# One decoder block on eight cores: which weight loads take the six passing slots, and one more step between an attention score and its turned probabilities

### What is the reference?

```
xn  = rms_norm(x, pre_mix_g);  proj = xn @ w_in              # split into 14 pieces
oa  = hgrn2(qa, fa, ia)        # gated linear recurrence, 8 heads of 128
oa  = head_norm(oa) * a_norm_g * silu(ga);  ya = oa @ w_proj_a
ob  = g0*o_cmp + g1*o_slc + g2*o_win   # sparse attention, 16 heads of 64, 4 key heads
yb  = ob @ w_proj_b
mix = (sigmoid(merge_a)*ya + sigmoid(merge_b)*yb) @ w_out
h   = x + rms_norm(mix, post_mix_g)
ff  = (silu(hn @ w_gate) * (hn @ w_up)) @ w_down,  hn = rms_norm(h, pre_ffn_g)
out = h + rms_norm(ff, post_ffn_g)
```

### What does the change do?

The six passing slots leave the list of those that (X,0) hands over and stand at the end of `slot_at`; they are first written when (X,0) is done, as before. The loads from ("pa2", 2) on, numbers 210 to 215, take them, one each, and no other load does. `retired_by` goes. A group that is handed over now enters the ring when the unit that last used the ring's front slot is not older than the group's reader. GpSimd waits for the units of the first two and of the next two of those six loads. `TURN_LAG` and `VALUE_LAG` are 3 and 5, and the list of places begins one unit earlier, at (mb1,5).

Which unit a load waits for, by the ring's plan:

| loads | before | after |
|---|---|---|
| up to 184 | as after | as before |
| 185 to 189 | (X,0) | (X,0) |
| 190 to 195 | (X,0) | the unit 30 places back, 160 to 165 |
| 196 to 209 | the unit 36 places back | the unit 30 places back |
| 210 to 215 | the unit 36 places back | (X,0) |
| 216 to 220 | the unit 36 places back | the unit 36 places back |
| 221 to 225 | the unit 30 places back | the unit 36 places back |
| 226 to 229 | (I,15), number 195 | the unit 36 places back |
| 230 to 249 | the unit 34 places back | (I,15), or the unit 36 to 40 places back |
| from 250 | the unit 34 places back | the unit 34 places back |

```diff
-TURN_LAG, VALUE_LAG = 2, 4
+TURN_LAG, VALUE_LAG = 3, 5
 STEPS = 2 * PAIRS

 STEP_AT = {place: n for n, place in enumerate(
-    [("mb1", 6), ("mb1", 7)] + [(b, q) for b in AFTER_ROUNDS for q in range(8)] + [("X", 0), ("X", 0, 1)])}
+    [("mb1", 5), ("mb1", 6), ("mb1", 7)] + [(b, q) for b in AFTER_ROUNDS for q in range(8)] + [("X", 0), ("X", 0, 1)])}
...
 HEADS_FREE, Y_FREE = ("X", 0), ("I", 15)
+FIRST_PASSING = ("pa2", 2)
...
-                               (HEADS_FREE, [Z_AT + kb for kb in (28, 32, 36, 40, 52, 56)] + [121] + [Z_AT + kb for kb in (44, 48, 68, 72)]),
+                               (HEADS_FREE, [121] + [Z_AT + kb for kb in (44, 48, 68, 72)]),
                                (Y_FREE, [0, 4, 8, 112])):
...
-        retired_by = {slot_at.index(Z_AT + kb): AT[s] for kb, s in (
-            (28, ("pa2", 0)), (32, ("pa2", 0)), (36, ("o0", 0)), (40, ("o0", 0)), (52, ("o0", 0)), (56, ("o0", 0)))}
+        passing = [len(slot_at) + n for n in range(6)]
+        slot_at += [Z_AT + kb for kb in (28, 32, 36, 40, 52, 56)]
...
         freed_by = {r: reader for reader, slots in handed_back.items() for r in slots}
+        freed_by.update({r: AT[HEADS_FREE] for r in passing})
         for u in range(len(STREAM)):
-            for reader in [v for v in handed_back if v <= u - len(ring)]:
+            for reader in [v for v in handed_back if v <= last.get(ring[0], -1)]:
                 ring = handed_back.pop(reader) + ring
-            r = ring.pop(0)
-            if u + len(ring) < retired_by.get(r, len(STREAM)):
+            if 0 <= u - AT[FIRST_PASSING] < len(passing):
+                r = passing[u - AT[FIRST_PASSING]]
+            else:
+                r = ring.pop(0)
                 ring.append(r)
...
-            gp_slots, xr_slots = list(retired_by)[0:2], list(retired_by)[2:4]
-            wait_unit(pool, max(last[r] for r in gp_slots))
+            wait_unit(pool, AT[FIRST_PASSING] + 1)
             pool.dma_start(GP[0:1], g_post).then_inc(gp_in, 16)
-            wait_unit(pool, max(last[r] for r in xr_slots))
+            wait_unit(pool, AT[FIRST_PASSING] + 3)
             pool.dma_start(XR[:], x_own).then_inc(xr_in, 16)
```

### Where does the old version spend its time?

One profiled execution on the slowest core, in us unless ns is written; L12 is line 12 of the kernel. 1 busy time (PEld: TensorE's weight loads), 2 busy tenths in 40 slices (PEclk: granted clock), 3 DMA queues, 4 the chain that ended last, 5 costly groups with the idle time before them and its releaser, 6 DMA issues.

```text
span 984.8 us, 11326 instructions; the slowest of 8 cores (979.4 to 984.8 us)
## 1 busy us (share of the span) xinstructions
PE 870.4 (88%) x4475; PEld 445.1 (45%) x4475; DVE 241.8 (25%) x415; ACT 207.9 (21%) x337; POOL 28.2 (3%) x29
## 2 busy tenths in 40 slices
PE   8999999999999999889999999887777777776775
PEld 7666875565666675556664343322121222111110
DVE  5757333324346443530012020000000000000001
ACT  3623432112232233544221221010000001000000
POOL 5400000000000000000000000000000000000000
PEclk9999999999999999999999989999999999999998
DMA  8957558888966459939979999999999999999995
GB/s 260 324 177 233 192 182 241 270 279 267 286 228 217 148 191 295 341 116 312 340 230 321 326 333 324 340 320 341 321 344 322 337 322 330 339 324 336 327 339 190
DMA packets 77572, 277.36 MB, mean 282 GB/s; under 512 B 8768, under 2 KB 8816, under 8 KB 77456
## 3 DMA queue, kind: packets, MB, share of 16 engines
q1 hardware_dynamic: 76800, 274.38, 85.2%
q0 software_dynamic: 720, 2.26, 0.9%
HBM read 275.03 MB, written 0.52 MB: 280 GB/s over the span
## 4 chain that ended last, share of the span: by engine, by line
PE 45%; DMA 35%; DVE 2%; ACT 1%; issue 1%; DVEq 0%; SPq 0%; ACTq 0%
PE ps L506 44%; DMA w_raw<-in_w 35%; PE ps L555 1%; DVE negmax L1475 1%; DVE probs L1485 0%; DVEq L1355 0%; SPq L435 0%; DVE y L1756 0%; ACT w_hi L1017 0%; ACT probs L1077 0%; DVE rsum L1483 0%; DVE w_lo L1360 0%; ACT junk L1152 0%; ACT own_out L1044 0%; PE ps L734 0%
## 5 line engine op out<-in xcount | busy, mean ns | idle before, releaser
L506 PE MATMUL ps<-w_raw,h_gained 128*64 128x512 f32 x704 | 182.3, 619 | 50.2 <-DMA w_raw<-in_w 49.6
L506 PE MATMUL ps<-w_raw,hidden 128*64 128x512 f32 x352 | 95.1, 616 | 39.7 <-DMA w_raw<-in_w 38.3
L1360 DVE TENSOR_TENSOR w_lo<-w_raw,w_hi 128x1024 fp32r<-128x1024 f32 x56 | 77.4, 1383 | 183.4 <-ACT w_hi L1017 183.1
L506 PEld LDWEIGHTS ps<-w_raw,h_gained 128*64 128x64 f32 x704 | 39.8, 137 | 174.6 <-DMA w_raw<-in_w 121.5
L506 PE MATMUL ps<-w_raw,own_x 128*64 128x512 f32 x448 | 107.6, 604 | 0.0
L506 PE MATMUL ps<-x_hi,w_hi 128*128 128x512 f32 x256 | 104.7, 415 | 2.9 <-ACT w_hi L1017 2.4
L506 PE MATMUL ps<-x_lo,w_hi 128*128 128x512 f32 x256 | 99.0, 391 | 0.0
L506 PE MATMUL ps<-x_hi,w_lo 128*128 128x512 f32 x256 | 98.7, 390 | 0.0
L1017 ACT ACTIVATE w_hi<-w_raw 128x1024 fp32r<-128x1024 f32 x56 | 59.2, 1057 | 152.0 <-DMA w_raw<-in_w 132.2
L506 PEld LDWEIGHTS ps<-w_raw,hidden 128*64 128x64 f32 x352 | 17.9, 134 | 115.4 <-DMA w_raw<-in_w 95.1
L506 PEld LDWEIGHTS ps<-x_hi,w_hi 128*128 128x128 f32 x256 | 48.9, 191 | 29.3 <-issue 15.9
(11 more groups left out here) (285 smaller groups left out, 853.7 us busy)
## 6 DMA issues: line engine op xcount, KB each, us to landing
w_raw<-in_w SPq DMA_DIRECT2D x504, 512.0 KB, 18.2
x_in<-in_x_t SPq DMA_DIRECT2D x8, 512.0 KB, 13.8
w_raw<-in_x_tok SPq DMA_DIRECT2D x8, 512.0 KB, 14.1
cmp_in_k<-cmp_in_k POOLq DMA_DIRECT2D x2, 256.0 KB, 5.1
cmp_in_v<-cmp_in_v POOLq DMA_DIRECT2D x2, 256.0 KB, 7.2
rope_k<-in_rope_k POOLq DMA_DIRECT2D x1, 512.0 KB, 6.9
x_own<-in_x_own POOLq DMA_DIRECT2D x1, 512.0 KB, 6.3
out<-y SPq DMA_DIRECT2D x4, 128.0 KB, 2.3
```

Source lines behind the costliest of these rows:

```text
L506: return nc.tensor.matmul(o, l, r, start=start, stop=stop, skip_group_check=True)
L1360: tt(low[r][:], raw[r][:], whi[p][:].bitcast(F32), SUB).then_inc(lo_ready, 1)
```

### How fast was the old version?

| | us |
|---|---|
| median of 3 runs | 987.77 (987.0 to 989.46) |
| the profiled execution | 986.56 |
| its span, slowest core (core 5) | 984.8 |
| spans of the 8 cores | 979.4 to 984.8 |
| granted TensorE clock, mean of a core | 0.960 to 0.993 |
| TensorE busy in the span | 870.4 (88%) |
| weight loads from HBM | 275 MB, 280 GB/s over the span |

### What did the forecast say?

The prediction took weights arriving one after another as the bound: the kernel ends when the last byte lands. Attention's 4.7 plus the slots' 8.6 made 13.3 us off 987.77, forecast 974.5 us, range 971.3 to 980.5.

### What happened to the run time?

New time over old: 0.9899, so faster.

The changed kernel takes 979.22 us, the median of 4 runs (975.87, 976.5, 981.94 and one of 1056.24; 976.5 is the median without that one). Its ratio to the kernel before, measured beside it, is 0.9899, with a 95% interval of 0.9855 to 0.9944: 10.0 us less, 5.5 to 14.3. The forecast was 13.3 less, a ratio of 0.9865, which lies in both intervals. The profiled execution took 975.87 us against 986.56. The run of 1056.24, and cores of one die in three of the profiles further down (2 and 3 in slots_only and slots_again, 0 to 3 in lags_only), were disturbed; ratios and means leave them out, and rows are of core 5, on the other die.

The account below looks back on a forecast made before the run.

Parts of the forecast that it names:

- Attention's term: Attention before (X,0): the turn's nine waits for weighed probabilities go, so (X,0) comes 4.7 us earlier (0 to 7.1).
- The evictions' two waits: TensorE in attention: two waits for the block's eviction, 1.2 us each, stay; only the high end of 7.1 counts them.
- with the probabilities a place old that 0.27 us is gone: One attention step: the turn no longer waits 0.27 us, from TensorE ready at 387.56, for VectorE's weighing.
- The slots' term: Weight loads from 446 to 530 us: the rearranged slots keep the queue filled, gaining 8.6 us (7.8 to 9.4).
- load 209: Tightest place of the new slot order: issued at 478.2, landed by 483.4 against 484.6 before, so nothing is lost.
- The hole: DMA rest after 488 us: load 221 waits for (I,12), 123 GB/s from 504 to 513; closing it gives 8.6 us.
- It costs nothing while it lands within 9 us: GpSimd's gain row g_post, issued at about 532.6, is read by TensorE 9.2 us later; cost 0.
- They are the same bytes: GpSimd's two moved loads, the gain row g_post and x_own, move the same bytes, only later; cost 0.
- The neighbour's gain: Rival: closing the core's DMA rest wins nothing as neighbours used that bandwidth; only attention's 4.7 stays, 983.1 us; 8%.
- attention gives nothing: Rival: in attention the exponential's wait replaces the turn's, leaving only the slots' 8.6, 979.2 us; 10%.
- third hole: Rival of no change, 987.8 us: another DMA rest as large, say at loads 190 to 209, and attention giving nothing; 5%.
- Slower by a late gain row: Rival: g_post lands so late in block o0 that TensorE and the loads wait; at 40 us landing, 992.8 us; 3%.

Follow-up runs that it names:

- slots_only: The whole change with attention's edit undone (lags 2 and 4, first place (mb1,6)): ratio 0.992 to the kernel before, 7.9 us less.
- slots_again: The slots' edit alone once more, attention as in the kernel before, on a third chip: ratio 0.994 to the kernel before, 5.9 us less.
- lags_only: The kernel before with only lags 3 and 5 and the first place (mb1,5): ratio 0.9966 to the kernel before, 3.3 us less.
- early_only: The whole change with lags 2 and 4, the first place still (mb1,5): ratio 0.9892 to the kernel before, 10.7 us less.
- the second pair of profiles: The kernel before and the whole change, both unchanged, run once more in one group: ratio 0.987, 12.8 us less.
- own_again: The whole change with ScalarE's block eviction ahead of the exponential at (mb1,7) and (mb2,7), third chip: ratio 0.9916 to the kernel before, 8.3 us less.
- x_late: The whole change with x_own loaded after unit 232, behind the second norm's gain row, third chip: ratio 0.9907 to the kernel before, 9.2 us less.
- lags_again: Attention's edit alone once more, slots as in the kernel before, on a third chip: ratio 0.9975 to the kernel before, 2.5 us less.

### Why the prediction came out as it did

**The bound** was right. The stream of weights sets the end; past 530 the kernels run at the same rates, and the slots' 7.1 us came back at the end: 7.9 and 5.9 by the clock. For attention this is less sure. Its 4.0 us at (X,0) gave 3.3 (an interval that reaches to none) and 2.5 (1.4 to 3.7).

**Attention's term** was 4.7 and measured 4.0. All nine waits went, as forecast, and none came back on the exponential, which kept 0.36 of its 0.4 us. The evictions' two waits stayed at 1.2, as said. The wait for VectorE's ob, 0.4 in the profile before, grew to 0.7, which the forecast didn't name: TensorE arrives earlier and VectorE does not. So 4.4 us of waits went and 4.0 were won. The missing 0.4 is the first score: it was to cost about 1 us ahead of (V,7) and to be saved again behind it. It cost 1.1, and of the 5.1 us won behind (V,7) 4.4 are waits, so only 0.7 came back. The hand-back that it delayed cost nothing that shows, as forecast. The reason given was only partly right: "with the probabilities a place old that 0.27 us is gone" holds for each step, but by early_only 2.4 of the 4.0 come with the moved places alone, at the old distance. The two edits were costed as one, so the sum did not suffer.

**The slots' term** was 8.6 (7.8 to 9.4) and measured 7.1 to the last landing, 6.5 within loads 185 to 249. The mechanism held: no wait over 3.6 us, 343 GB/s where 123 had been, load 209 in time. What missed is the size of the term. The hole itself was priced well: loads 219 to 231 and x_own, which landed among them, are 6.8 MB, 20.6 us at 330 GB/s, and took 28.9. So the hole lost 8.3 us, near the 8.6, and it is closed (19.0 us for the 12 loads alone). What the sum had at nothing are its two neighbours. Loads 185 to 219 take 0.8 us longer (1.1 in the second pair of profiles), where the loads now wait for the unit 30 places back; on each of the three chips the kernels with the new plan take longer there than the one with the old. Loads 231 to 249 take 2.7 us longer, of which x_own's bytes are 1.6 and 1.1 are not explained. 8.3 less 0.8 and 1.1 is 6.4, as measured. That the wait for a nearer unit is the cause of the 0.8 is argued only. The sum also took core 5 of one execution for all: by load the stretch 185 to 249 shrank by 8.8 us on core 5 and by 4.5 to 8.8 on the eight, and in the second pair by 7.6 on core 5. I took loads 190 to 209 to cost nothing because load 209 would be in time, and looked at no other load there. (By the plan load 231 waits for the unit 36 places back, not 37; that changes nothing in the sum.)

**GpSimd's loads.** "It costs nothing while it lands within 9 us" held, with 6.2, and TensorE waited for nothing there. The margin was 2.4 us on core 5, and in own_again 0.1 us on core 1, where the row took 8.5 us to land, so it was thin. On core 5 the gain row goes out 8.6 us before the read, and not 9.2, and lands in 6.2, not 5.6. For x_own, "They are the same bytes" agrees with x_late.

**The rivals.** The neighbour's gain is refuted by all cores' rates and by the 7.0 us of the second pair of profiles. That attention gives nothing is refuted at (X,0) on every core. No third hole opened at 190 to 209; the loads up to 219 lost the 0.8 us named above. Slower by a late gain row did not come near. In time, 13.3 less was forecast and 10.0 and 12.8 measured; by the terms 11.1. That 13.3 lies in both intervals owes something to their width: on the third chip own_again (7.0 to 9.7 less) and x_late (7.7 to 10.6 less), which are the whole change but for small edits, stay clear of it. The middle of the forecast was some 2 us too high, the range right.

### What carries over to other kernels?

Read a stream of loads through a ring by the unit each load waits for: the longest single wait of the issuing engine and the GB/s beside it find the hole, the total of its waits does not. Price the hole as missing bytes over the rate of a full stretch, from the mean of all cores and from more than one execution. Look at every load whose distance becomes shorter, not only at the tightest, and at the loads just behind the hole. A slot that can serve only once belongs where the ring would run dry, not where it happens to come free.

### What did the runs show of the hardware?

The full stream's rate differs between chips more than these edits move it: core 5 moves 331 to 334 GB/s over 627 to 955 in the profiles of the two kernels and of the first two groups, 330 in those of the third, and the kernel before took 990.0 to 992.3 us on that third chip against 984.1 to 989.5 elsewhere. x_own's 512 KB on GpSimd's queue took 5.3 to 8.6 us from issue to landing on the eight cores of the kernel before, just ahead of the hole (9.9 on core 5 of lags_again), and 9.3 to 11.0 in the kernel after, beside a full SyncE queue. The DMA share alone can hide rest: in lags_again 498 to 508 shows 0.79 at 156 GB/s, where full stretches show 1.00 at 330; half the bytes are missing, and a fifth of the share.
